# A four-layer float32 model on one core: the weight slab buffers start 64 bytes further along the partition

**Profiler page.** How to read it: one execution, slowest core, us unless ns; L and a number is a source line. 1 busy time by engine, 2 the same in 40 slices (tenths; PEclk the granted TensorE clock), 3 DMA queues, 4 the chain that set the end, 5 groups by cost and what they waited for, 6 DMA issues and landing times.

```text
span 3098.1 us, 45081 instructions
## 1 busy us (share of the span) xinstructions
PE 3057.2 (99%) x19070; PEld 2614.6 (84%) x19070; DVE 1979.3 (64%) x2723; ACT 1490.0 (48%) x2068; POOL 150.2 (5%) x158
## 2 busy tenths in 40 slices
PE   9999999999999999999999999999999999999999
PEld 7999887888789998989887788789998886888777
DVE  7667449754575765758447855566674568554774
ACT  5444436554443444435335753444344657454673
POOL 0000000300000000000000200000000005000150
PEclk9999999999999999999999999999999999999999
DMA  4232321132122322232221123122323220222202
GB/s 159 96 112 93 120 72 67 43 113 92 69 90 91 113 90 108 87 111 105 95 93 68 55 76 110 61 96 88 110 96 105 82 96 29 72 100 95 82 31 87
DMA packets 49544, 275.40 MB, mean 89 GB/s; under 512 B 5312, under 2 KB 8896, under 8 KB 26304
## 3 DMA queue, kind: packets, MB, share of 16 engines
q1 hardware_dynamic: 49344, 272.53, 24.7%
HBM read 270.41 MB, written 2.10 MB: 88 GB/s over the span
## 4 chain that ended last, share of the span: by engine, by line
PE 89%; DVE 6%; ACT 2%; issue 2%; DMA 0%; DVEq 0%; POOL 0%; SPq 0%; ACTq 0%; POOLq 0%
PE banks L348 59%; PE banks L3365 20%; PE banks L2614 1%; PE banks L2655 1%; ACT weights L2995 1%; DVE weights L3043 1%; PE banks L1684 1%; PE banks L1834 1%; PE banks L1650 0%; ACT slab_hi L316 0%; DVE x_blocks_lo L3611 0%; PE banks L1670 0%; DVE weights_turned L3064 0%; PE banks L1847 0%; PE banks L3748 0%
## 5 line engine op out<-in xcount | busy, mean ns | idle before, releaser
L316 ACT ACTIVATE slab_hi<-slab_raw 128x2048 fp32r<-128x2048 f32 (+2 forms) x210 | 357.3, 1701 | 641.6 <-PE banks L348 616.3
L348 PE MATMUL banks<-x_hi,slab_hi 128*128 128x512 f32 x1536 | 608.0, 396 | 2.8 <-DVE x_lo L435 2.3
L348 PE MATMUL banks<-x_hi,slab_lo 128*128 128x512 f32 x1536 | 598.7, 390 | 0.0
L348 PE MATMUL banks<-x_lo,slab_hi 128*128 128x512 f32 x1536 | 598.7, 390 | 0.0
L323 DVE TENSOR_TENSOR slab_lo<-slab_raw,slab_hi 128x2048 fp32r<-128x2048 f32 (+2 forms) x206 | 416.5, 2022 | 189.5 <-ACT slab_hi L316 189.3
L348 PE MATMUL banks<-hidden_parts,slab_hi 128*128 128x512 f32 x1280 | 394.5, 389 | 0.0
L3365 PE MATMUL banks<-x_blocks_hi,x_area_parts 128*128 128x256 f32 x1616 | 378.3, 283 | 0.0
L348 PEld LDWEIGHTS banks<-x_hi,slab_hi 128*128 128x128 f32 x1536 | 288.8, 188 | 70.2 <-issue 8.9
L348 PEld LDWEIGHTS banks<-x_lo,slab_hi 128*128 128x128 f32 x1536 | 288.9, 188 | 61.3 <-issue 2.9
L348 PEld LDWEIGHTS banks<-x_hi,slab_lo 128*128 128x128 f32 x1536 | 288.7, 188 | 60.8
L3365 PE MATMUL banks<-x_blocks_hi,slab_lo 128*128 128x256 f32 x1024 | 289.7, 283 | 0.0
(11 more groups left out here) (453 smaller groups left out, 5441.8 us busy)
## 6 DMA issues: line engine op xcount, KB each, us to landing
slab_raw<-slabs SPq DMA_DIRECT2D x195, 1024.0 KB, 4.8
slab_raw<-slabs SPq DMA_DIRECT2D x64, 704.0 KB, 4.1
slab_raw<-slabs SPq DMA_DIRECT2D x16, 640.0 KB, 3.9
h<-xT SPq DMA_DIRECT2D x8, 256.0 KB, 5.9
memory<-memT SPq DMA_DIRECT2D x2, 1024.0 KB, 5.3
out<-h SPq DMA_DIRECT2D x7, 256.0 KB, 4.9
constants<-con SPq DMA_DIRECT2D x1, 1412.5 KB, 10.2
slab_raw<-slabs SPq DMA_DIRECT2D x4, 256.0 KB, 4.9
```

The source lines that it names most:

```text
L316: self.nc.scalar.activation(self.wh[:, g % self.HIGHS, 0:w], self.raw[:, g % self.RAWS, 0:w], ACT.Copy).then_inc(self.hi_ready, 1)
L348: mm = self.nc.tensor.matmul(out, left[a], right[c], start=start and n == 0, stop=stop and n == 2)
```

**Old kernel.**

| what | before |
|---|---|
| median of three runs | 3096.45 us |
| span of the profiled execution | 3098.1 us |
| the profiled execution's own time | not recorded apart; the nearest is the runs' median, 3096.45 us |
| PE busy | 3057.2 us (99%), 19070 matmuls |
| PE weight loads busy | 2614.6 us (84%) |
| DVE, ACT, POOL busy | 64%, 48%, 5% |
| granted TensorE clock | 9 (of 9) tenths or more in all 40 slices |
| chain that ended last | PE 89%, DVE 6%, ACT 2%, issue 2% |
| of it by line | matmuls of L348 59%, of L3365 20% |
| mean of one L348 matmul, 512 columns | 389 to 401 ns |
| mean of one L3365 matmul, 256 columns | 280 to 288 ns |

**Computes.**

```python
def swiglu_ffn(x, w_in, w_out):
    gate, up = jnp.split(x @ w_in, 2, axis=-1)
    return (jax.nn.silu(gate) * up) @ w_out
...
for l in range(DEPTH):                                   # D_MODEL 1024, D_FF 2816, DEPTH 2
    h = h + 0.5 * swiglu_ffn(rms_norm(h, ffn1_norm[l]), ffn1_w_in[l], ffn1_w_out[l])
    h = h + hybrid_mixer(rms_norm(h, mix_norm[l]), w_in[l], ...)
    h = h + memory_cross_attention(rms_norm(h, xattn_norm[l]), rms_norm(mem, mem_norm[l]), ...)
    h = h + 0.5 * swiglu_ffn(rms_norm(h, ffn2_norm[l]), ffn2_w_in[l], ffn2_w_out[l])
...
for i in range(DEPTH):
    h = hybrid_layer(h, p[i], positions, ...)            # two attentions, an output projection, a gate
```

**Change tried.** The raw and low slab buffers start 64 bytes further on than before, and the high buffers too, measured from the end of the x buffers (`RAW_AT` 64; `HIGH_AT` 24640 where it was 24576). The slots take 41216 bytes where they took 40960, so that everything behind them would lie 256 bytes further. Two tables of the constants (1024 bytes of each partition) are dropped, so the scratch region lies 768 bytes lower in all. A helper view over the high slots is replaced by direct slices of the same values.

```diff
-CON, N_CON = columns([("ident", P), ("cumul", S), ("neg_tail", P), ("neg_ones", P), ("heads64", P),
+CON, N_CON = columns([("ident", P), ("cumul", S), ("heads64", P),
...
+    RAW_AT, RAW_ROW = 64, SLAB + 0
+    HIGH_AT, HIGH_ROW = 24640, SLAB + 0
+    SLOTS = 41216
...
-        raw = self.top
-        self.raw = keep("slab_raw", [P, self.RAWS, SLAB])
-        self.wl = self.at("slab_lo", [P, self.RAWS, SLAB], raw, F32R)
-        self.wh = keep("slab_hi", [P, self.HIGHS, SLAB], F32R)
+        raw = self.top + self.RAW_AT
+        self.raw = self.at("slab_raw", [P, self.RAWS, self.RAW_ROW], raw)
+        self.wl = self.at("slab_lo", [P, self.RAWS, self.RAW_ROW], raw, F32R)
+        self.wh = self.at("slab_hi", [P, self.HIGHS, self.HIGH_ROW], self.top + self.HIGH_AT, F32R)
+        self.top += self.SLOTS
...
-            a = self.high_slots[:, at:at + n, :]
+            return self.k.wh[:, at // 4, at % 4 * S:(at % 4 + n) * S]
```

More of the change, by code:

```diff
@@ L79, in constants @@
     put("cumul", np.concatenate([row <= col, np.ones((P, S - P))], 1))
-    put("neg_tail", -1.0 * (row >= col))
-    put("neg_ones", -1.0)
     put("heads64", row // 64 == col // 64)
@@ L342, in wide_weights @@
         return tuple(a.rearrange("p (s k c) -> p k s c", s=2, k=KC // 2)[:, i]
-                     for a in (self.wh[:, g % self.HIGHS, :], self.wl[:, g % self.RAWS, :]))
+                     for a in (self.wh[:, g % self.HIGHS, 0:SLAB], self.wl[:, g % self.RAWS, 0:SLAB]))
     def products(self, out, left, right, start, stop):
@@ L3230, in __init__ @@
         self.spare = {dt: k.at(n, [P, 16, S], k.xa_at, dt) for dt, n in ((F32R, "x_area_parts"), (F32, "x_area"))}
-        self.high_slots = k.wh[:].rearrange("p h (n c) -> p (h n) c", c=S)
         self.fifths = k.at("fifth_product", [P, 2, self.COLS], k.xa_at + 6 * 2048)
```

**Outcome.** Change in run time: +1.0%.

The kernel became slower: 3128.16 us (3127.77 to 3129.76, four runs) against 3096.34 us before. The ratio is 1.0103, with a 95% interval of 1.0089 to 1.0118. The granted clock averages 0.998 in the profiled execution of before and 1.000 in that of after.

What follows compares the result with a forecast made beforehand. TensorE, busy 99% of the span, was taken to bound the kernel. Between gains of 24 us (256-column matmuls alone) and 80 us (all), about 40 us was expected: 3056 us, range 2990 to 3106 us.

Steps and rivals of the forecast that it cites:

- TensorE's pace bounds the kernel: Whole kernel: TensorE is busy 99% of the span at full granted clock, mostly in matmul runs in which nothing waits.
- an address acts only on it: Whole kernel: moving the slabs can change only the matmuls' excess; order, waits and other engines' work stay as they are.
- about 13.4 ns beyond its columns: Matmul runs of 512 and 256 columns: each matmul takes about 13.4 ns more than its columns need at 2.4 GHz.
- at 7 ns for all, 80 us: Upper term: about 8,060 matmuls of 512 columns and 3,360 of 256 each save 7 ns, 80 us in all.
- The 7 ns: Saving claimed per weight load out of step with the moving operand, about half the excess of each matmul.
- the lower term, 24 us: About 3,360 matmuls of 256 columns put out of step: 7 ns saved on these alone, 24 us.
- the matmuls on sums of weight blocks kept beside x gain nothing: Matmuls on the x-area sums: these stay aligned with their moving operand, so no gain was expected.
- The rival: 512-column matmuls on slabs: 64 bytes forward costs 3 ns on each of 8,060, 24 us more, 3120 us; slower had chance 0.20.

**Why the prediction was wrong.**

**The main cause.** A 512-column matmul on a slab takes 233 ns with the slab 64 bytes out of step and 227 ns in step (at the same place modulo 256 bytes as what moves past it), over some 7,100 matmuls: 43 us. The 256-column ones gain 2 ns or less each, 11 us in all. The difference is the measured 32 us. Matmuls in a kernel of nothing else, with no other engine at work, showed the same two paces for these offsets, 226.7 and 233.3 ns; with the slabs put back alone the kernel took 3097.44 us beside 3098.22 us for the kernel before; and with the slabs left where the change put them and the x buffers moved by the same 64 bytes, the matmuls of x were back at 227 ns and the kernel at 3102.34 us.

**That TensorE's pace bounds the kernel, and that an address acts only on it: right.** The busy times of the other engines moved by 1.2 us at most, and the pace of the matmuls, summed over all their starts, accounts for the loss.

**That each matmul carries about 13.4 ns beyond its columns: right as a reading, wrong as a promise.** The excess was taken for something that going out of step would cut. At 512 columns it went to 20 ns. With the matmuls alone, in step was the quickest of the eight offsets tried at 512 columns, and the slowest, with one other, at 256.

**The step that failed** is the carrying over of a gain from 256 columns to 512: "at 7 ns for all, 80 us". The 7 ns came from nine 256-column matmuls, 1.06 us in place of 1.08, of which every third had its weights 192 bytes out of step. The offset wasn't that of the change, and the width was that of under a third of its matmuls. At 64 bytes the 256-column gain was 2 ns in place of 7, so that the lower term, 24 us, came out at 7 us for slabs and at 11 us with the sums kept beside x; and at 512 columns, the width of the rest, the sign was the other way. With the slabs 192 bytes out of step in place of 64, the 512-column matmuls lost 19 us and the 256-column ones won 16, and the kernel took 3098.73 us beside 3098.22 us for the kernel before. So even at the offset that it came from, the 7 ns came out at 5 for the 256-column matmuls and as a loss for the others.

**That the matmuls on sums of weight blocks kept beside x gain nothing, since these stay in step: nearly right.** They gained 3.4 us. Every third matmul among them runs on a slab, which may be why; no run tests it.

**The rival was nearly the outcome.** It said that 64 bytes forward are worse than none for every 512-column matmul. It read the price from four matmuls on the head table, a stationary operand 64 bytes out of step under 512 columns, and forecast 3120 us. It had the direction and nearly the count, and half the size: 3 ns for a measured 6 to 6.6 on slabs. It rested on rows with both the offset and the width of the change, and got 0.20. Four matmuls may be too few to show a settled pace. The slab matmuls right behind the head table (they start at 2420.19 us in the trace of before) are in step, and still eight of them take 1.84 us, 230 ns each, and only the next eight are back at 1.82 us, 227 or 228 each:

```profile
2422.03 0.39 PE L348 MATMUL banks<-x_hi,slab_lo 128*128 128x512 f32 x1
...
2423.85 0.39 PE L348 MATMUL banks<-x_lo,slab_hi 128*128 128x512 f32 x1
```

**What stays open** is why the place of one operand against the other matters. With the low slabs alone out of step the kernel took 3121.1 us, 23 us more and not a third of 32; with the matmuls alone, one out-of-step block of three costs 4.4 ns on the average and all of them 6.6 ns. So the cost belongs to the sequence of matmuls, not to one block. That a weight load and a running matmul clash is argued from this and not shown, and no run here names the unit in which they would. The Trainium skill ("TensorE: Matmul & The Clock Gate", Step-by-step: what each phase is for) says that loading the next tile's weights takes no read bandwidth from the running matmul, as the two have separate read ports. If nothing else in them clashed, no offset should matter; these runs differ by 6.6 ns a matmul with the offset alone, so here the measurement decides. The same page of the Trainium skill (Back-to-back issue gap) gives columns / 2.4 + 2.5 ns for an isolated matmul, an estimate of 215.8 ns at 512, and about 131 ns for a stream of weight loads and 512-column matmuls. With fp32r operands and a new weight block for each, no offset came below a mean of 226.7, so neither figure holds here.

**What to carry to other kernels.**

When a tuned kernel is nearly all matmuls, each with a new stationary block, look at the place of the stationary buffers against the moving ones within 256 bytes: 64 bytes cost this kernel 1%. Keep them in step for 512 columns, and measure before moving them for 256. Read the pace from the starts of matmuls in a long stretch with no wait, not from the first few. When a neighbouring case is used as a price, take the one with both the shape and the offset of the change: four rows of it gave the right sign and half the size.

**What the runs showed of the hardware.**

- The same fp32r matmul of 512 columns with a fresh 128x128 stationary block took 226.7 ns with both operands at the same place within 256 bytes, 228.9 with the stationary one 192 bytes on, and 232.5 to 234.2 at the other six multiples of 32. Moving the other operand by 64 bytes gave 228.9, the same as 192 on the stationary one; moving both gave 226.7. All these are means of 60 matmuls.
- With 256 columns, in step isn't the best place: 120.0 ns there and at 160 bytes, against 117.3 to 118.7 at the other six.
- With the low blocks alone 64 bytes on, or the high blocks alone, 512 columns took 231.1 ns on the average, two thirds of the cost of all.
- These mean paces hardly depend on the other engines: 226.8 and 227.3 ns in step, 233.3 and 233.3 with the slabs 64 bytes on, with ScalarE, VectorE and the DMA engines all idle and with all of them at work.
- A pace can take several matmuls to settle. Eight in-step matmuls behind four out-of-step ones took 230 ns each, and the next eight 227 or 228.
